# A decoder trunk on one core: row loads moved to ScalarE's queue, gate stores reordered, one copy shared by two engines

**Profiler page.** How to read it: one execution, slowest core, us unless ns; L and a number is a source line. 1 busy time by engine, 2 the same in 40 slices (tenths; PEclk the granted TensorE clock), 3 DMA queues, 4 the chain that set the end, 5 groups by cost and what they waited for, 6 DMA issues and landing times. The chain is left out here.

```text
span 1273.2 us, 19465 instructions
## 1 busy us (share of the span) xinstructions
PE 1158.2 (91%) x7916; PEld 920.3 (72%) x7916; DVE 779.5 (61%) x1194; ACT 600.6 (47%) x899; POOL 87.5 (7%) x159
## 2 busy tenths in 40 slices
PE   6999999999389999979899999989878999999983
PEld 6987777777267777757577887857766877888862
DVE  2136666653576675556576533342458989998986
ACT  4247666651122232322353332143456877888872
POOL 1000000003002111111000000000030000000011
PEclk9999999999699999999999999989979999999997
DMA  9574565679734545543745342400098999999975
GB/s 281 148 222 122 167 196 151 209 211 212 183 91 118 138 118 138 138 137 97 292 155 180 88 149 76 130 26 17 1 322 298 396 397 400 400 397 399 400 285 188
DMA packets 240188, 256.85 MB, mean 202 GB/s; under 512 B 52455, under 2 KB 178561, under 8 KB 238049
## 3 DMA queue, kind: packets, MB, share of 16 engines
q1 hardware_dynamic: 233044, 235.08, 55.8%
q0 software_dynamic: 6912, 20.46, 5.6%
q10 hardware_dynamic: 141, 0.04, 0.0%
HBM read 214.09 MB, written 41.46 MB: 201 GB/s over the span
## 5 line engine op out<-in xcount | busy, mean ns | idle before, releaser
L240 PE MATMUL bank<-xn_hi,w_hi 128*128 128x512 f32 (+1 forms) x664 | 282.5, 425 | 26.2 <-DVE conv_y L960 22.7
L242 PE MATMUL bank<-xn_hi,w_lo 128*128 128x512 f32 (+1 forms) x664 | 262.9, 396 | 0.0
L241 PE MATMUL bank<-xn_lo,w_hi 128*128 128x512 f32 (+1 forms) x664 | 262.8, 396 | 0.0
L235 DVE TENSOR_TENSOR w_lo<-raw,w_hi 128x1024 fp32r<-128x1024 f32 x106 | 129.8, 1224 | 201.8 <-ACT w_hi L223 201.5
L240 PEld LDWEIGHTS bank<-xn_hi,w_hi 128*128 128x128 f32 (+1 forms) x664 | 126.2, 190 | 64.0 <-DVE conv_y L960 23.4
L223 ACT ACTIVATE w_hi<-raw 128x1024 fp32r<-128x1024 f32 x106 | 111.3, 1052 | 113.5 <-PE bank L242 113.5
L241 PEld LDWEIGHTS bank<-xn_lo,w_hi 128*128 128x128 f32 (+1 forms) x664 | 126.6, 191 | 31.3 <-issue 6.9
L242 PEld LDWEIGHTS bank<-xn_hi,w_lo 128*128 128x128 f32 (+1 forms) x664 | 126.2, 190 | 28.9
L1157 DVE TENSOR_TENSOR xn_lo<-piece,xn_hi 128x1024 fp32r<-128x1024 f32 x76 | 88.8, 1219 | 3.6 <-ACT xn_hi L1152 3.4
L1152 ACT ACTIVATE xn_hi<-piece 128x1024 fp32r<-128x1024 f32 x76 | 77.1, 1066 | 20.5 <-DMA piece<-in_w_e_up 10.1
L1757 PE MATMUL bank<-xn_hi,x_hi 128*128 128x512 f32 x188 | 75.7, 403 | 7.9 <-DVE xn_lo L1157 7.9
(11 more groups left out here) (373 smaller groups left out, 1984.0 us busy)
## 6 DMA issues: line engine op xcount, KB each, us to landing
raw<-in_w_in SPq DMA_DIRECT2D x66, 512.0 KB, 4.3
piece<-in_w_e_up SPq DMA_DIRECT2D x11, 2048.0 KB, 20.5
piece<-in_w_e_gate SPq DMA_DIRECT2D x9, 2048.0 KB, 18.4
piece<-in_w_e_down SPq DMA_DIRECT2D x9, 2048.0 KB, 20.5
rkv<-in_w_e_gate SPq DMA_DIRECT2D x7, 2048.0 KB, 17.9
rkv<-in_w_e_down SPq DMA_DIRECT2D x7, 2048.0 KB, 20.3
rkv<-in_w_e_up SPq DMA_DIRECT2D x5, 2048.0 KB, 21.7
raw<-in_wkv_mem SPq DMA_DIRECT2D x16, 512.0 KB, 4.2
```

The lines of the kernel that those rows point to most:

```text
L235: ops.tensor_tensor(w_lo[:, u % RING, :, 0:wide], raw[:, n % RAWS, :, 0:wide], w_hi[:, u % RING, :, 0:wide].bitcast(F32), ALU.subtract).th ...
L240: nc.tensor.matmul(out[0:wide, :], w_hi[:, n, k, 0:wide], hi[:, k, :], start=first, stop=False)
L241: nc.tensor.matmul(out[0:wide, :], w_hi[:, n, k, 0:wide], lo[:, k, :], start=False, stop=False)
L242: return nc.tensor.matmul(out[0:wide, :], w_lo[:, n, k, 0:wide], hi[:, k, :], start=False, stop=end)
```

**Old kernel.**

| | before |
|---|---|
| median of 3 runs | 1277.95 us (1271.07 to 1279.24) |
| the profiled execution | 1275.14 us, span 1273.2 us, mean granted TensorE clock 0.967 |
| TensorE matmul / weight load busy | 1158.2 us (91%) / 920.3 us (72%) |
| VectorE busy | 779.5 us (61%) |
| ScalarE busy | 600.6 us (47%) |
| GpSimd busy | 87.5 us (7%) |
| DMA | 256.85 MB, mean 202 GB/s |
| software queue (GpSimd's) | 6912 packets, 20.46 MB |

**Reference program.**

```python
# one layer; the part that the change touches
rw = shift_mix(p[..., :RW_COLS], mu_in[l])            # r, k, v and the low-rank inputs
kk = kk / maximum(sqrt(sum(kk * kk)), L2_EPS)         # per head of 64
y = wkv7_scan(rh, decay, kh, vh, -kk, kk * aa)        # state S (16 heads, 64 x 64), 512 steps:
#   sa = S a_t ; S = S * w_t + sa b_t^T + v_t k_t^T ; y_t = S r_t
cx, cb, cc = conv_cols (3 x 1024 columns)
y_b = cb * causal_dwconv(cc * cx, conv_w[l])          # 3 taps
g_a, g_b = sigmoid(gate_cols + gate_b[l])             # 2 x 1024 columns
merged = g_a * (y_a @ w_br_a[l]) + g_b * (y_b @ w_br_b[l])
x = x + merged @ w_mix_out[l]
# then cross-attention into 256 memory tokens, a top-2-of-16 mixture of experts, a final RMSNorm
```

**Change tried.**

- The row loads of b, k and v: before, GpSimd issues 24 loads of 256 KB in one go as soon as the scores' matrices are in (`m_in`). After, ScalarE issues 18 of them, one to three after each of the first eight fillers of the solve. Six are left out, because with the two buffers of `turn_v` exchanged their rows already lie where they are read.
- In the chunk loop SyncE stores the results of the previous chunk's fillers, and refills the ring, before it waits for the end of the current chunk; before, it waited first.
- The right-hand side `qs` of each chunk is copied half by VectorE and half by ScalarE; before, VectorE copied both halves.
- One more slice of filler stands between the first group of matmuls and the second: (0, 1, 2), (3, 4, 5), (6, 7) in place of (0, 1), (2, 3, 4), (5, 6, 7).
- The last rounding of weights of the first block, and the load that depends on it, move to the start of the second.

```diff
--- before.py
+++ after.py
@@ -383,7 +383,6 @@
                 load_raw(sp, KVN + 36)
                 store_rows(PAIRS - 1)
                 store_scores(PAIRS - 1)
-                load_raw(sp, KVN + 37)
 
             @block.tensor
             def _(pe):
@@ -632,8 +631,7 @@
                     nc.scalar.activation(lb[:, :, swapped(j), :], chunks(aa[:, j, :]), ACT.Copy).then_inc(lb_ok, 1)
                     nc.scalar.activation(lb[:, :, 1 - swapped(j), :], chunks(rkv[:, 8 + j, :]), ACT.Copy).then_inc(lb_ok, 1)
                     high(act, 9 + 3 * j)
-                for u in range(31, 33):
-                    high(act, u)
+                high(act, 31)
 
             @block.vector
             def _(dve):
@@ -742,7 +740,6 @@
                     nc.vector.tensor_tensor(bonus[:, :], bank[6][:, :], v, ALU.mult).then_inc(bonus_ok, 1)
                 low(dve, nc.vector, 31)
                 masks(PAIRS - 1)
-                low(dve, nc.vector, 32)
 
 
         yT = rkv[:, 0:8, :]
@@ -770,7 +767,7 @@
             tt_in = [tt_in0, tt_in1]
             staged = [a.sem(f"staged{u}") for u in range(STAGES)]
             turn_bk = (aa, rkv[:, 8:16, :])
-            turn_v = (rkv[:, 16:24, :], rkv[:, 0:8, :])
+            turn_v = (rkv[:, 0:8, :], rkv[:, 16:24, :])
             HP = PAIRS // 2
 
             def row_bank(c):
@@ -831,6 +828,7 @@
 
                 pairs_stored(sp)
                 sp.dma_start(inv[:, :, :, :], m_scr).then_inc(m_in, 16)
+                refill(DONE - 1)
                 for f in range(DONE, BEFORE):
                     store(f - 2)
                     refill(f)
@@ -839,13 +837,13 @@
                 for f in range(BEFORE - 2, BEFORE):
                     store(f)
                 for c in range(NCH):
+                    if c >= 1:
+                        for f in fillers(c - 1):
+                            store(f)
+                            refill(f)
                     if c + STAGES < NCH:
                         sp.wait_ge(y_mm, 2 * c + 2)
                         stage(c + STAGES)
-                    if c >= 1:
-                        for f in fillers(c - 1):
-                            refill(f)
-                            store(f)
                 store(NF - 1)
                 sp.wait_ge(yb_out, 16 * PAIRS)
                 for n in range(2):
@@ -863,15 +861,6 @@
 
                 pairs_stored(pool)
                 nc.gpsimd.memset(state[:, :, :], 0.0).then_inc(clear, 1)
-                pool.wait_ge(m_in, 16)
-                for half in range(2):
-                    for h in range(2):
-                        src = slice(HD * h + C * half, HD * h + C * half + C)
-                        for g in range(2):
-                            js = slice(HP * g, HP * g + HP)
-                            nc.gpsimd.dma_start(turn_bk[half][first_rows(h, g), js, :], b_scr[src, js, :]).then_inc(rows_in, 16)
-                            nc.gpsimd.dma_start(turn_bk[half][second_rows(h, g), js, :], k_scr[src, js, :]).then_inc(rows_in, 16)
-                            nc.gpsimd.dma_start(turn_v[half][second_rows(h, g), js, :], v_scr[src, js, :]).then_inc(rows_in, 16)
                 pool.wait_ge(solved, 1)
                 nc.gpsimd.dma_start(t_scr, inv[:, :, :, :]).then_inc(t_out, 16)
                 pool.wait_ge(t_out, 16)
@@ -880,6 +869,15 @@
                 for c in range(2, NCH):
                     pool.wait_ge(u_mm, 2 * c - 2)
                     load_solved(c)
+
+            def bring_back(at):
+                g, h, half = at // 4, at // 2 % 2, at % 2
+                js, src = slice(HP * g, HP * g + HP), slice(HD * h + C * half, HD * h + C * half + C)
+                if g == 1 or half == 1:
+                    nc.scalar.dma_start(turn_bk[half][first_rows(h, g), js, :], b_scr[src, js, :]).then_inc(rows_in, 16)
+                if g == 1 or half == 0:
+                    nc.scalar.dma_start(turn_bk[half][second_rows(h, g), js, :], k_scr[src, js, :]).then_inc(rows_in, 16)
+                    nc.scalar.dma_start(turn_v[half][second_rows(h, g), js, :], v_scr[src, js, :]).then_inc(rows_in, 16)
 
             def made(f):
                 return FILL + f + 1
@@ -909,13 +907,21 @@
                 def ahead(f):
                     high(act, FILL + f + 4)
 
+                ahead(DONE - 1)
                 pairs_stored(act)
                 for f in range(DONE):
                     post(f)
+                act.wait_ge(m_in, 16)
                 for f in range(DONE, BEFORE):
                     post(f)
                     ahead(f)
+                    if f < DONE + 8:
+                        bring_back(f - DONE)
                 for c in range(NCH):
+                    act.wait_ge(q_mm, 2 * c + 2)
+                    if c >= 1:
+                        act.wait_ge(u_mm, 2 * c)
+                    nc.scalar.activation(qs[:, HP:PAIRS, :], bank[row_bank(c) + 1][:, 0:HP * HD].rearrange("p (j v) -> p j v", j=HP), ACT.Copy).then_inc(q_ok, 1)
                     for g in range(2):
                         act.wait_ge(u_mm, 2 * c + g + 1)
                         if c >= 2:
@@ -935,8 +941,6 @@
 
             @block.vector
             def _(dve):
-                pairs_stored(dve)
-                nc.vector.memset(conv_u[:, 0:2], 0.0)
 
                 def post(f):
                     if f >= CONVS:
@@ -968,13 +972,16 @@
                     if c >= 2:
                         dve.wait_ge(y_mm, 2 * (c - 1))
                     else:
-                        dve.wait_ge(rows_in, 16 * 24)
+                        dve.wait_ge(rows_in, 16 * 18)
                     cs = slice(C * c, C * c + C)
                     for half in range(2):
                         to = slice(C * half, C * half + C)
                         nc.vector.transpose(lbx[c % 2][:, :, to], turn_bk[half][:, :, cs]).then_inc(turned, 1)
                         nc.vector.transpose(uv[c % 2][:, :, to], turn_v[half][:, :, cs]).then_inc(turned, 1)
 
+                ahead(DONE - 1)
+                pairs_stored(dve)
+                nc.vector.memset(conv_u[:, 0:2], 0.0)
                 for f in range(DONE):
                     post(f)
                 step = Steps(dve, solve_step)
@@ -1001,12 +1008,10 @@
                     post(f)
                     ahead(f)
                 for c in range(NCH):
-                    for g in range(2):
-                        js = slice(HP * g, HP * g + HP)
-                        dve.wait_ge(q_mm, 2 * c + g + 1)
-                        if c >= 1:
-                            dve.wait_ge(u_mm, 2 * c - 1 + g)
-                        nc.vector.tensor_copy(qs[:, js, :], bank[row_bank(c) + g][:, 0:HP * HD].rearrange("p (j v) -> p j v", j=HP)).then_inc(q_ok, 1)
+                    dve.wait_ge(q_mm, 2 * c + 1)
+                    if c >= 1:
+                        dve.wait_ge(u_mm, 2 * c)
+                    nc.vector.tensor_copy(qs[:, 0:HP, :], bank[row_bank(c)][:, 0:HP * HD].rearrange("p (j v) -> p j v", j=HP)).then_inc(q_ok, 1)
                     if c + 1 < NCH:
                         turn_chunk(c + 1)
                     if 1 <= c <= PAIRED:
@@ -1071,7 +1076,7 @@
                                                         start=False, stop=False, skip_group_check=True)
                             if n == HP - 1:
                                 last.then_inc(q_mm, 1)
-                    filler(first, range(KT) if c == 0 else (0, 1) if c < NCH - 1 else (4, 5))
+                    filler(first, range(KT) if c == 0 else (0, 1, 2) if c < NCH - 1 else (4, 5))
                     pe.wait_ge(tt_in[x], 64 * (c // 2 + 1))
                     pe.wait_ge(q_ok, 2 * c + 2)
                     if c >= 1:
@@ -1084,7 +1089,7 @@
                                 last = nc.tensor.matmul(bank[2 - row_bank(c) + g][us, HD * n:HD * n + HD], ttx[x][us, j, :], qs[us, j, :], start=True, stop=True)
                             if n == HP - 1:
                                 last.then_inc(u_mm, 1)
-                    filler(fillers(c)[-1 if c == 0 else 0], (0, 1, 2, 3) if c == 0 else (2, 3, 4) if c < NCH - 1 else (6, 7))
+                    filler(fillers(c)[-1 if c == 0 else 0], (0, 1, 2, 3) if c == 0 else (3, 4, 5) if c < NCH - 1 else (6, 7))
                     pe.wait_ge(u_ok, 4 * c + 4)
                     for n in range(HP if c < NCH - 1 else 0):
                         for g in range(2):
@@ -1107,7 +1112,7 @@
                         filler(fillers(c)[1], (4, 5, 6, 7))
                         continue
                     if c < NCH - 1:
-                        filler(first, (5, 6, 7))
+                        filler(first, (6, 7))
                     for f in fillers(c)[1:]:
                         filler(f, range(KT))
         wkv.close()
```

**Effect.** Change in run time: -2.9%.

| | before | after |
|---|---|---|
| median | 1278.03 us (1271.07 to 1279.24, 4 runs) | 1238.95 us (1236.75 to 1241.69, 4 runs) |
| ratio after / before, 95% interval | | 0.9705 (0.9671 to 0.9739) |
| profiled execution: time, span, clock | 1275.14 us, 1273.2 us, 0.967 | 1236.75 us, 1234.8 us, 0.978 |
| TensorE / VectorE / ScalarE busy | 1158.2 / 779.5 / 600.6 us | 1154.1 / 774.6 / 606.5 us |
| solve: first product to last step | 293.83 to 381.14, 87.3 us | 292.48 to 355.82, 63.3 us |

By the medians the kernel is 39.1 us faster, by the two profiled executions 38.4 us. The stretches of the table account for the latter: the first chunk starts 25.3 us sooner, the 15 steps between chunks are 12.85 us shorter, and all that comes later is unchanged (658.1 and 657.9 us) and only moved.

A forecast was written before the change was run, and what follows sets the result against it. VectorE's solve, which TensorE awaits before the first chunk, then TensorE chunk by chunk, set the pace. Solve 26, gate stores 7 and split copy 2 sum to 35 us, from 1278 to 1243 us, range 1228 to 1261.

The forecast's parts named there:

- the solve ends 26 us sooner: In VectorE's solve: with the row loads spread, its end, at 381.3 us, comes 24 to 28 us sooner, taken as 26.
- TensorE's recovered time: Before the first chunk: TensorE still finishes its fillers early and waits for VectorE, so nothing is added for it.
- spread, the store lands within a few us: In the solve: 18 loads over eight fillers put at most 768 KB beside one tile, so conv_y's store lands within a few us.
- gate stores ahead give back 7 us: In the chunk loop: of ScalarE's 40.4 us of waits 9 us are exposed; stores ahead of the wait give back 7.
- the split copy gives 2 us: In each chunk: about 0.4 us off a chain that filler matmuls mostly cover, 2 us in all.
- The way to a slower kernel: In the solve: ScalarE's issues hold it or the weight loads, solve ends about 20 us later, 1298 us; slower by over 1%: 0.03.

**Why the prediction was right in its sum, and where it missed.**

**The cause.** The prediction said 1243 us (1228 to 1261), from 1278; measured were 1238.95 us. The main cause is the one it named. GpSimd's burst of 24 loads (6.3 MB) of rows took 67.6% of all DMA engines' time between 293 and 335 us, in the middle of the solve; a store of `conv_y` and the weight loads beside it took 26 to 27 us to land, ScalarE waited for the store, and VectorE, which sets the end of the solve, stood idle for 25.17 us. With those loads alone changed (18 instead of 24, on ScalarE's queue, spread over eight tiles) the kernel went from 1276.5 to 1255.7 us: the store, behind the same two weight loads of its own queue, released ScalarE after 4.15 us, and VectorE was idle for 2.46 us. Putting the 18 loads back into one burst in the changed kernel, on ScalarE's hardware queue, took it from 1239 to 1253.7 us: the store landed in 13.7 us instead of 4.0, and VectorE stood idle behind it for 12.09 us instead of 2.42; 6.76 us more it was idle because ScalarE was busy issuing. So a burst costs time on a hardware queue as well as on GpSimd's. What the six loads left out are worth by themselves was not run.

**Step "the solve ends 26 us sooner".** It ended 25.3 us sooner (381.14 to 355.82), but the step gave all of it to the row loads. With the loads moved alone the first chunk came 19.6 us sooner. The rest, 5.6 us, came only with the other edits: 2.2 us of earlier start of the solve and 3.6 us within it, where the same code varies by 2.4 us from one execution to another. So the step's size was right for the whole change; for the loads alone it was up to 6 us too generous. That TensorE's recovered time is not to be added held too: TensorE still waited 5.4 us for the transposed rows before the first chunk, 6.9 us before.

**Step "spread, the store lands within a few us".** It did: 4.0 us. What the step did not see is that spreading alone does not secure it. With the same 18 loads in the same batches, but issued by GpSimd as TensorE finished each filler, the second store took 11.7 us and the kernel 1248.2 us: one batch of 768 KB was issued just ahead of the store and two while it was under way. In the changed kernel ScalarE waits for the store itself, and its next batch came only when the store had landed. With GpSimd held to ScalarE's pace the second store took 4.0 us again, but the third 8.2 us, and the kernel 1244.5 us (1242.5 to 1246.1, against 1242.5 to 1248.8 us at TensorE's pace). So the pace decides when the second store lands; what is left between GpSimd's queue and ScalarE's, 5.5 us by the medians, stays open.

**Step "gate stores ahead give back 7 us".** Right in size: with the old order put back into the changed kernel it took 1246.0 us, 7.0 us more, and the 15 steps between chunks grew by 7.7 us. ScalarE's 40.4 us of waits for gate stores were indeed mostly slack. The place was read less exactly. The prediction took about 10 us as due for the first step behind the chunks with two fillers, which took 17.34 us; it is 11.19 us now. It did not count the step after that, which went from 12.21 to 9.69 us. And of the 1.9 us that it found in the four steps ahead, the order of the stores gives 0.4 us.

**Step "the split copy gives 2 us".** This term was too large, and the sum had none for the shifted filler slice. The split alone is worth 1.3 us: with both copies on VectorE, in one execution, the 15 steps take 204.92 us instead of 203.60. But split copy and shifted slice together are worth 5.1 us (216.45 us before, 211.33 with only the old order of the stores), which leaves 3.8 us for the slice; it was not run by itself. Half of the 5.1 us, 2.7, stands in the last four steps. The prediction held that filler matmuls mostly cover this chain. In a chunk with one filler they do not: VectorE's transposes, a rounding of 1.23 us and the copy end last, and TensorE's weight load for the group that needs the copy started 0.06 us after it; the load was idle for 1.29 us there before and 0.65 us after. Where the other half of the 5.1 us comes from, in steps that were also held by late stores, is open. By the profiled executions the gain is 38.4 us where the sum had 35: the solve gave 0.7 us less, the gate stores 0.7 us more, copy and slice 3.1 us more than forecast, and 0.2 us came behind the chunks.

**The way to a slower kernel**, in which the issues hold up ScalarE or the weight loads for some 20 us, did not come. A batch of one to three loads took ScalarE's queue 1.5 us at most in the changed kernel; eighteen in one go took 8.4 us, and even that kernel, at 1253.7 us, stayed 23 us faster than the kernel before beside it (1276.5 us).

**Why the small queue loses so much.** A burst of ScalarE, an engine with a queue of its own, held SyncE's store for 13.7 us. That agrees with the Trainium skill, DMA: Bandwidth & Descriptors, section Issuing engines are not separate DMA queues, by which transfers started by different engines run on the same 16 DMA engines and several issuers save only time of issue. How unequal the sharing was, the DMA view of the kernel before shows for 305 to 317 us (queue: packets, MB, share of 16 engines; q0 are the row loads, q1 is SyncE's queue):

```profile
q0 software_dynamic: 443, 2.41, 90.7%
q1 hardware_dynamic: 444, 0.23, 11.4%
```

By packets the two queues moved the same, by bytes SyncE's got 9%: a packet of the row loads holds 5.4 KB, one of SyncE's 0.5 KB. Beside this burst 512 KB of weights took 26.5 us to land, instead of 4.5 us in the changed kernel. The same page of the Trainium skill, section Queues, rings and completion order, says that an engine takes turns between its queues packet by packet, and these rows agree. Not every stretch does. From 297 to 303 us SyncE's queue moved no packet at all, though a weight load had been issued at 297.77 us, and beside ScalarE's burst it moved 541 packets against 266 (309 to 317 us). No run changed the size of a packet, so that the size is the cause is argued and not shown.

**What to carry to other kernels.**

Look for bulk transfers that nobody needs soon and that are issued in one go: the price is not on the engine that issues them but on the small store or load of another queue, and behind it on whoever reuses that buffer. Issue them in pieces (1239 us here, against 1253.7 us in one burst), and if one can, from an engine whose program order already waits for the transfer that must not be delayed (1239 us, against 1248.2 us from GpSimd at TensorE's pace). To see what a late store costs, compare the step of a loop in disturbed and undisturbed turns instead of adding up waits: 40.4 us of waits were worth 7 to 8 us. Compare the whole loop, as the loss can fall into the turns behind the waits.

**What the runs showed of the hardware.**

- The DMA engines were full (share 1.03) at 221 GB/s with loads of 256 KB into 32 partitions beside 512 KB weight loads (305 to 317 us of the kernel before); in the later stages of the same kernel, with loads of 2 MB, they move 400 GB/s. So a spare share has to be reckoned at the rate of the transfers that run there; which property of them sets the rate no run separated.
- In the same 12 us the row loads and SyncE's queue moved 443 and 444 packets, and 2.41 and 0.23 MB.
- A store of 256 KB on another queue took 3.4 and 6.7 times as long to land beside a burst: 26.8 us beside 6.3 MB issued by GpSimd, 13.7 us beside 4.7 MB issued by ScalarE, 4.0 us beside single batches.
